# A hybrid decoder layer: products of split weights against plain fp32 products in 32-column groups

**Profile.** The page is one execution under the profiler, slowest core; times in us unless marked ns, Lnnn a source line. Parts: engine busy times, 40 slices in busy tenths (PEclk is TensorE's granted clock), DMA queues, the critical chain, the costliest instruction groups (busy, mean ns, idle before and its releaser), DMA issues.

```text
span 385.3 us, 4897 instructions; the slowest of 8 cores (382.6 to 385.3 us)
## 1 busy us (share of the span) xinstructions
PE 366.2 (95%) x1770; PEld 249.3 (65%) x1770; DVE 304.4 (79%) x447; ACT 245.1 (64%) x318; POOL 45.4 (12%) x78
## 2 busy tenths in 40 slices
PE   7999999999999999999999989987999999989994
PEld 4988686867778887758668668643655666545331
DVE  0665987769897804898889887999999999999721
ACT  3465653778685607778777958765667887867311
POOL 1010003050505000500403203020000000000000
PEclk9999999999999999999999999998998999999998
DMA  7996495633637121638349468788899999999971
GB/s 213 312 262 236 124 292 164 204 106 111 218 109 220 30 79 30 204 110 313 124 160 351 134 239 293 236 268 286 270 310 339 350 352 340 350 340 300 315 258 27
DMA packets 13383, 86.47 MB, mean 224 GB/s; under 512 B 1496, under 2 KB 2152, under 8 KB 3375
## 3 DMA queue, kind: packets, MB, share of 16 engines
q1 hardware_dynamic: 12649, 85.63, 68.1%
q10 hardware_dynamic: 710, 0.53, 0.5%
HBM read 85.36 MB, written 0.26 MB: 222 GB/s over the span
## 4 chain that ended last, share of the span: by engine, by line
PE 48%; DVE 40%; issue 5%; ACT 4%; POOL 0%; ACTq 0%; DVEq 0%; POOLq 0%
DVE w_lo L881 21%; PE bank L1318 7%; PE bank L1313 6%; PE bank L1314 6%; PE bank L1579 5%; PE bank L1388 5%; PE bank L1392 5%; PE bank L1389 5%; DVE u_c L1237 3%; PE bank L1296 3%; DVE xc L1016 2%; ACT w_hi L553 2%; DVE l L1040 1%; PE bank L1442 1%; DVE u_c L1228 1%
## 5 line engine op out<-in xcount | busy, mean ns | idle before, releaser
L881 DVE TENSOR_TENSOR w_lo<-w_raw,w_hi 128x2048 fp32r<-128x2048 f32 x66 | 149.3, 2285 | 12.6 <-ACT w_hi L553 12.5
L553 ACT ACTIVATE w_hi<-w_raw 128x2048 fp32r<-128x2048 f32 x63 | 118.9, 1908 | 2.2 <-PE bank L1318 2.2
L1313 PE MATMUL bank<-w_hi,h_hi 128*66 128x512 f32 (+1 forms) x144 | 57.8, 401 | 0.0
L1314 PE MATMUL bank<-w_hi,h_lo 128*66 128x512 f32 (+1 forms) x144 | 56.6, 393 | 0.0
L1388 PE MATMUL bank<-h_hi,w_hi 128*128 128x512 f32 x128 | 51.3, 401 | 0.0
L1389 PE MATMUL bank<-h_lo,w_hi 128*128 128x512 f32 x128 | 50.4, 394 | 0.0
L1318 PE MATMUL bank<-w_lo,h_hi 128*66 128x512 f32 (+1 forms) x144 | 39.4, 396 | 1.5 <-DVE w_lo L881 1.5
L1313 PE MATMUL bank<-w_hi,g_hi 128*66 128x512 f32 x88 | 35.5, 403 | 0.3 <-issue 0.3
L1314 PE MATMUL bank<-w_hi,g_lo 128*66 128x512 f32 x88 | 35.3, 401 | 0.0
L1392 PE MATMUL bank<-h_hi,w_lo 128*128 128x512 f32 x128 | 32.4, 395 | 0.0
L1318 PEld LDWEIGHTS bank<-w_lo,h_hi 128*66 128x66 f32 (+1 forms) x144 | 22.6, 160 | 13.0 <-DVE w_lo L881 3.4
(11 more groups left out here) (190 smaller groups left out, 548.4 us busy)
## 6 DMA issues: line engine op xcount, KB each, us to landing
w_raw<-weights_dram SPq DMA_DIRECT2D x77, 1024.0 KB, 7.4
x_in<-x_dram SPq DMA_DIRECT2D x4, 512.0 KB, 10.8
lru_w<-lru_w_dram SPq DMA_DIRECT2D x1, 1024.0 KB, 19.8
v_own<-v_tm ACTq DMA_DIRECT2D x2, 132.0 KB
x<-x_dram SPq DMA_DIRECT2D x1, 264.0 KB
g_post<-gains_dram SPq DMA_DIRECT2D x1, 264.0 KB
g_pref<-gains_dram SPq DMA_DIRECT2D x1, 264.0 KB
valid<-there_dram SPq DMA_DIRECT2D x1, 256.0 KB, 21.2
```

The costliest lines, as they stand in the source:

```text
L553: A(w_hi[PART_SLOT[n]][:, :], w_raw[RAW_SLOT[n]][:, :], ACT.Copy).then_inc(hi_ready, 1)
L881: V.tensor_tensor(w_lo[PART_SLOT[n]][:, :], w_raw[RAW_SLOT[n]][:, :], w_hi[PART_SLOT[n]][:, :].bitcast(F32), ALU.subtract).then_inc(lo_rea ...
L1313: MM(psum, xh, part_of(w_hi, n, k), start=first, stop=False)
L1314: return MM(psum, xl, part_of(w_hi, n, k), start=False, stop=False)
```

**Old kernel.**

| | before |
|---|---|
| time, median of 3 runs | 388.4 us |
| time of the profiled execution | 387.02 us |
| its span on the slowest core | 385.3 us (382.6 to 385.3 us on the 8 cores) |
| PE busy | 366.2 us (95%) |
| weight loads (PEld) busy | 249.3 us (65%) |
| DVE busy | 304.4 us (79%), of it 149.3 us in 66 `w_lo` |
| ACT busy | 245.1 us (64%), of it 118.9 us in 63 `w_hi` |
| read from HBM | 85.36 MB, 222 GB/s over the span |
| chain of work that ended last | PE 48%, DVE 40%, issue 5%, ACT 4% |

**Computes.**

```python
h = rmsnorm(x, norm_pre_mix)                       # (512, 1024)
xa, ga, q, fz, vi, og, gate_a, gate_b = split(h @ w_in, 8)      # 8 x 1024 columns
xa = causal_dwconv(xa, conv_a_w, conv_a_b)         # 4 taps
ya = rg_lru(xa, ...) * gelu(ga)                    # two 128x128 block products per head, a scan over tokens
ob = rmsnorm_per_head(hgrn2(q, fz, vi, lb)) * hg_norm_g
yb = ob * silu(og)
mix = sigmoid(gate_a) * (ya @ w_branch_a) + sigmoid(gate_b) * (yb @ w_branch_b)
x = x + rmsnorm(mix @ w_out, norm_post_mix)
up = causal_dwconv(rmsnorm(x, norm_pre_ffn) @ w_up, conv_f_w, conv_f_b)   # 5632 columns, 3 taps
u_gate, u_val = split(up, 2)
x = x + rmsnorm((gelu(u_gate) * u_val) @ w_down, norm_post_ffn)
```

**Patch.** The splits of weights and activations are gone, and with them `w_hi`, `w_lo` and all their buffers. All matmuls read fp32 operands, the weights straight from the slot in which they landed. The ring has 14 slots from the start and takes in two more areas later. The products for v, fz, xa and the gates are cut into four matmuls with 32 columns of weights each (the stationary operand), which write rows 0, 32, 64 and 96 of one bank.

For own tokens two tiles, which are the two column halves of one weight matrix, are worked on together. `own_rounds` puts 32 own tokens by 512 columns into each of the four groups; `halo_rounds` multiplies the first 32 of the 66 tokens by 256 columns in each group, and only the 2 halo tokens of it are used. The order of the tiles becomes pairwise, the transposes after it work on the new layout, and the norm over a head is made with channels as rows: one matmul with a matrix of ones per head sums the squares.

```diff
-RING, MORE_RING = 4, 8
-PARTS = 3
+Q = 32
+RING = 14
...
-            def over_hi(psum, n, xh, xl, k, first):
-
-                MM(psum, xh, part_of(w_hi, n, k), start=first, stop=False)
-                return MM(psum, xl, part_of(w_hi, n, k), start=False, stop=False)
-
-            def over_lo(psum, n, xh, k, last):
-
-                return MM(psum, xh, part_of(w_lo, n, k), start=False, stop=last)
-
-            def half_tile(psum, n, xh, xl, k0, first, last):
-
-                hi_landed(n)
-                for k in range(KT):
-                    over_hi(psum, n, xh(k0 + k), xl(k0 + k), k, first and k == 0)
-                lo_landed(n)
-                for k in range(KT):
-                    ins = over_lo(psum, n, xh(k0 + k), k, last and k == KT - 1)
-                return ins.then_inc(tile_done, 1)
...
+            def own_rounds(tiles, x, k0, acc, first, last, blocks=range(KT)):
+
+                for k in blocks:
+                    for q in range(4):
+                        t = HALO + Q * (q % 2)
+                        ins = MM(acc[Q * q:Q * q + Q, :], x[:, k0 + k, t:t + Q],
+                                 w_raw[RAW_SLOT[tiles[q // 2]]][:, HALF * k:HALF * k + HALF],
+                                 start=first and k == 0, stop=last and k == KT - 1, skip_group_check=True)
+                return ins
+
+            def halo_rounds(tiles, x, k0, acc, first, last, blocks=range(KT)):
+
+                for k in blocks:
+                    for q in range(4):
+                        c = HALF * k + QUART * (q % 2)
+                        ins = MM(acc[Q * q:Q * q + Q, :], x[:, k0 + k, 0:Q],
+                                 w_raw[RAW_SLOT[tiles[q // 2]]][:, c:c + QUART],
+                                 start=first and k == 0, stop=last and k == KT - 1, skip_group_check=True)
+                return ins
...
             def over_tokens(psum, j, part):
 
                 n = TILE[f"P{j}"]
-
-                def part_of(parts, k):
-                    c = D * part + P * k
-                    return parts[PART_SLOT[n]][:, c:c + P]
-
-                hi_landed(n)
+                raw_landed(n)
                 for k in range(KD):
-                    MM(psum, part_of(w_hi, k), h_hi[:, k, :], start=k == 0, stop=False)
-                    MM(psum, part_of(w_hi, k), h_lo[:, k, :], start=False, stop=False)
-                lo_landed(n)
-                for k in range(KD):
-                    ins = MM(psum, part_of(w_lo, k), h_hi[:, k, :], start=False, stop=k == KD - 1)
+                    for c in range(4):
+                        col0 = D * part + P * k + Q * c
+                        ins = MM(psum[Q * c:Q * c + Q, :], w_raw[RAW_SLOT[n]][:, col0:col0 + Q], h_fm[:, k, :],
+                                 start=k == 0, stop=k == KD - 1, skip_group_check=True)
                 return ins
...
-                    hi, lo = lru_hi[:, j, g, :], lru_lo[:, j, g, :]
-                    MM(bank[b][:, :], hi, xc_hi[:, :], start=True, stop=False)
-                    MM(bank[b][:, :], hi, xc_lo[:, :], start=False, stop=False)
-                    MM(bank[b][:, :], lo, xc_hi[:, :], start=False, stop=True).then_inc(gates_done, 1)
+                    for c in range(4):
+                        rows = slice(Q * c, Q * c + Q)
+                        ins = MM(bank[b][rows, :], lru_w[:, j, g, rows], xc[j % 2][:, :], start=True, stop=True,
+                                 skip_group_check=True)
+                    ins.then_inc(gates_done, 1)
```

More of the change, by code:

```diff
@@ L39, with pair, up_pair @@
 LAST = PRE - (NT - 1) * P
-COLS = 64
 HALF = D // 2
+QUART = D // 4
 KT = 4
 WT = KT * HALF
-RING, MORE_RING = 4, 8
-PARTS = 3
-SLOTS = [["ga0"], ["q1"], ["ga1"], ["v1"], ["og0", "gA0"], ["og1", "gA1"], ["gB0", "gB1"], []]
+Q = 32
+RING = 14
+SLOTS = [["gaa", "gab"], ["oga"], ["ogb"], ["gAa"], ["gAb"], ["gBa"], ["gBb"], []]
 N_UPG = 2 * FF // HALF
[L51 to L56, removed]
+PAIRS = N_UPG // 2
+def pair(half):
+    return [f"{half[:-1]}{c}{half[-1]}" for c in range(2)]
+def up_pair(p, h):
+    return [f"up{2 * p + c}{h}" for c in range(2)]
+TILES = ["v0a", "v0b", "v1a", "v1b"] + pair("qa") + pair("qb")
+for _j, _fill in enumerate(SLOTS):
+    TILES += [f"P{_j}"]
+    for _f in _fill:
+        TILES += pair(_f)
+for _f in ("zaa", "zba", "zab", "zbb", "outa", "outb"):
+    TILES += pair(_f)
+for _p in range(PAIRS):
+    TILES += up_pair(_p, "a") + up_pair(_p, "b")
+TILES += [f"up{N_UPG - 1}a", f"up{N_UPG - 1}b"]
 TILES += [f"down{g}" for g in range(N_UPG)]
@@ L59 @@
 N_TILES = len(TILES)
+LOAD = [TILE[_n] for _n in ("v0a", "v0b", "v1a", "v1b", "P0")]
+LOAD += [_n for _n in range(N_TILES) if _n not in LOAD]
 HPC = 11
@@ L73, with place_raw @@
 GELU_S = 0.7978845608028654
[L76 to L98, removed]
+R_V, R_LRU = RING, RING + 1
+MORE_RING = RING + 2
+JOIN = {R_V: "gA1a", R_LRU: "za1a"}
+def place_raw():
+    free = [(-2, s) for s in range(RING)] + [(TILE[name], s) for s, name in JOIN.items()]
+    slot, prior, arrival, last, count = {}, {}, {}, {}, {}
+    for n in LOAD:
+        free.sort()
+        s = free.pop(0)[1]
+        slot[n], prior[n] = s, last.get(s, -1)
+        count[s] = count.get(s, 0) + 1
+        arrival[n], last[s] = 16 * count[s], n
+        free.append((n, s))
+    return slot, prior, arrival
+RAW_SLOT, RAW_PRIOR, ARRIVAL = place_raw()
+READS = [f"v{g}.{t}" for g in range(2) for t in range(NT)] + ["q", "q~", "qT0", "qT1", "ga", "ga~", "gaT0", "gaT1",
+         "og", "og~", "ogT0", "ogT1", "gA", "gA~", "gB", "gB~"]
+READ = {n: i + 1 for i, n in enumerate(READS)}
+TURNS = ["q", "ga", "og"]
+TURN_BANKS = {"q": (6, 7), "ga": (2, 3), "og": (2, 3)}
 def layer(nc, x, mask_in, wts, par, lru, gains, out):
@@ L176, in layer @@
         x_in = at("x_in", [P, NT, D], F32, off_v)
[L177 to L180, removed]
+        res, res_end = over(off_v + WT * 4)
+        x_own = res("x_own", [P, HALF])
+        x_halo = res("x_halo", [P, QUART])
+        g_post = res("g_post", [P, HALF + QUART])
+        g_pref = res("g_pref", [P, HALF + QUART])
         g_postf = res("g_postf", [P, HALF])
-        x1_own = at("x1_own", [P, HALF], F32, off_v + 2 * size([P, D]))
         off_vo = top[0]
         v_own = new("v_own", [P, D])
+        assert res_end[0] <= top[0]
         junk = at("junk", [P, D], F32, off_vo)
[L188 to L205, removed]
+        h_own = h_fm[:, :, PRE:T]
+        off_st = top[0]
+        st = new("st", [P, HALF + QUART])
+        sig_a = new("sig_a", [P, HALF + QUART])
+        sig_b = st
         q_fm = new("q_fm", [P, HEADS, M])
         ga_fm = new("ga_fm", [P, HEADS, M])
+        ga_t = new("ga_t", [P, HEADS, M])
+        sil = new("sil", [P, HEADS, M])
+        og_fm = ga_t
+        start, start_end = over(off_st)
+        h_tm = [start(f"h_tm{s}", [P, D]) for s in range(2)]
+        assert start_end[0] <= top[0]
+        off_y = top[0]
+        o_f = new("o_f", [P, HEADS, M])
+        o_rs = new("o_rs", [P, HEADS, M])
+        ya, yb = ga_fm, sil
+        o_sq = new("o_sq", [P, M])
         off_t = top[0]
@@ L397, in hcol @@
             return hc[:, j, c:c + 1]
[L400 to L422, removed]
+        ALL_CONSTS = 11
         @block.sync
@@ L646, in gates, with evacuate_turned @@
+            def evacuate_turned(w, dst):
+                act.wait_ge(turned, TURNS.index(w) + 1)
+                for c, b in enumerate(TURN_BANKS[w]):
+                    A(dst[:, KT * c:KT * c + KT, :].rearrange("p a b -> p (a b)"), bank[b][:, 0:KT * M], ACT.Copy)\
+                        .then_inc(own_read, 1)
             def gates(j):
@@ L696, in _, with o_root @@
+            def o_root(b):
+                act.wait_ge(o_ln, KT * b + KT)
+                four = o_rs[:, KT * b:KT * b + KT, :].rearrange("p a b -> p (a b)")
+                A(four, four, ACT.Exp, scale=-0.5).then_inc(o_exp, 1)
+            all_heads = lambda t: t[:, :, :].rearrange("p a b -> p (a b)")
             act.wait_ge(h_scaled, 2 * 2)
             v_tile(0, 0)
-            turn_hi(2)
-            split_hi(TILE["q0a"])
+            turn_a(2)
             v_tile(0, 1)
-            turn_hi(3)
+            turn_a(3)
@@ L712, in _ @@
+            for t in range(NT):
+                v_tile(1, t)
+            v_end(1)
             for j in range(HEADS):
[L713 to L722 removed]
+                if j == 1:
+                    evacuate("ga", st, ACT.Copy)
+                elif j == 3:
+                    evacuate("og", st, ACT.Copy)
+                elif j == 5:
+                    evacuate("gA", sig_a, ACT.Sigmoid)
+                elif j == 7:
+                    evacuate("gB", sig_b, ACT.Sigmoid)
@@ L813, in _ @@
[L813 to L823 removed]
+            o_log(HEADS - 1)
@@ L825, in gelu @@
+            nc.scalar.preload_act_table(ACT.Gelu_apprx_tanh)
             def gelu(g):
@@ L866, in _ @@
+            act.wait_ge(x1_rs, 2)
+            for p in range(PAIRS + 1):
+                up_out(p)
+                first_tap(2 * p)
```

(109 more changed lines are left out.)

1032 lines of the change are left out of this document (401 added, 631 removed).

**Forecast.** PE was taken to bound the kernel nearly everywhere, so the price of a product counts: 388 + 39 + 4 + 4 - 7 - 8 = 420 us, lowered to 416 us, 8 times in 10 between 397 and 432.

**Effect.** Run time went up by 2.7%.

The change made the kernel slower: 399.1 us against 388.4 us (medians of 3 executions each), a ratio of 1.0274 with a 95% interval of 1.0250 to 1.0297. In a later round it took 398.95 against 388.12 us (medians of 3 and 7 executions), a ratio of 1.0267 (1.0209 to 1.0325). The forecast of 416 us had the sign right and was 17 us too high. Executions in which some cores were granted a clearly lower clock than the others are left out of the comparisons, and where a round had hardly any other, its cores 0 to 3 alone are compared.

What follows compares the result with a forecast made beforehand.

Steps and rivals of the forecast that it cites:

- +39 us on this cost: v, fz, xa and gates: 208 blocks each grow by 0.187 us, from 0.69 to 0.877 us, together +39 us.
- the step for the own tokens: Own-token blocks of two tiles: 1.38 us becomes 0.877 us plus the halo round; over 108 blocks -7 to +12, taken +4.
- The upper bound: Own tokens: +12 us over 108 blocks if halo records run like the state product's short ones, 8 x 0.077 = 0.62 us.
- The price before: Own tokens in the kernel before: a block of two tiles cost 6 x 0.23 = 1.38 us.
- Small matmuls and transposes: More small transposes and the sums of squares were to add about 4 us.
- 7 back: PE idles 9.4 us from 250 to 365 us; 7 expected back as the waits for split tiles go.
- some 8 us: A leaner start and shorter stage borders were to save some 8 us.
- the freed VectorE and ScalarE are worth nothing otherwise: Beyond the recovered waits, DVE's and ACT's freed time was worth nothing, since neither ends the waits.
- The 4 us taken off at the end: The sum of 420 us was lowered to 416, since the halo may go at full pace.
- The strongest way to the other side: Four 32-column matmuls hide loads and waits, a block costs no more than three fp32r matmuls: near 375 us; faster by over 2%: 0.09.

**Why the prediction was right in sign and wrong in size.**

The main cause of the slower kernel is the price of the wide products, those for v, fz, xa and the gates. A block of 128x128 by 512 cost 0.705 us as three fp32r matmuls and costs 0.871 us as fp32 in four column groups; 208 of them add 34.4 us. Two runs show that this is the cause. With these products put back at three full-width fp32r matmuls (on one fixed pair of operands, without the splits) and all else as in the change, the kernel took 366.2 us beside 399.0 us. With only these products made fp32 in the kernel before it took 429.7 us beside 387.8 us. The prediction put +39 us on this cost, from 0.877 us for fp32 and 0.69 us for the split product. The fp32 price was right to 1%, and that four groups of 32 columns cost what two of 64 do was right. The split price was taken a little low, since the steps from start to start average 0.235 us over the kernel and not 0.23.

What failed is the step for the own tokens, a block of two tiles with its halo round, which the prediction put as "Over 108 blocks that is -7 to +12 us; I take +4". They gained 14.7 us by the count of the two traces, so this term was off by 18.7 us, and the true value lay outside its own bounds. Two parts of it were wrong. The price after was 1.324 us a block where +4 us stands for 1.417, which is 10 us over 108 blocks: the halo round, taken at 0.44 to 0.62 us, costs 0.445 us, as records of 256 columns in four groups start 56 ns apart. The upper bound came from the state product, whose records in two groups of 64 columns start 73 ns apart, and it doesn't carry over to four groups; in the change even 128-column records in four groups start 31 ns apart. The price before was read off a steady stretch as 1.38 us, where the count over the kernel gives 1.460 us, and that is the other 8.6 us: 3.2 us of it fell into the two stretches in which the granted clock stood at 1.2 GHz, 2.3 us are matmuls after which PE stopped, and the rest is small delays all along.

So not all of the gain is the packing of few rows into column groups. With the splits cut to an eighth and nothing else changed, the same split own products took 151.8 instead of 158.6 us on one core: some 6 to 7 of the 14.7 us are waits and clock, and some 8 us the packing (an estimate from these figures). No run changed the own products alone.

The other misses are smaller. Small matmuls and transposes were taken as +4 us and are +9.7. The sums of squares are 2.2 us of it, and others cost more in their new place or shape: the product of `q_pre` with the state, a full-width fp32 matmul of 66 columns, starts 158 ns before the next matmul, where the kernel before had 69 ns with other shapes. Part of this comes from the column groups around them. With the wide products at full width instead of in groups this product has 117 ns, and the one of `att` with the values 86 instead of 137 ns. With only the wide products put into groups in the kernel before, its unchanged 330 small matmuls took 33.2 instead of 29.4 us. Why they do was not tested.

The recovered time was a little better than foretold: "7 back" and "some 8 us" make 15, and 9.3 us of idle time and 8.1 us of matmuls that only keep the clock up make 17.4. With the splits cut to an eighth the kernel before became 13.4 us shorter, and its time without PE busy fell by 8.2 us on one core, so it is right that waits for the split tiles were most of the idle time to be had. The clock-keeping matmuls fell by 1.0 us only in that run; their 8.1 us come from the leaner order (24 of them for 80). It was too strong to say that the freed VectorE and ScalarE are worth nothing otherwise: the waits for `w_lo` stand at 6.1 us, but the shorter splits also took out pauses that no wait line names.

Term by term the sum of the prediction, 420 us, was too high by 4.5 us for the wide products, 18.7 for the own tokens and 2.4 for the recovered time, and too low by 5.7 for the small matmuls; the other 1 us is rounding and the time outside the span. The 4 us taken off at the end, for a halo at full pace, made up for part of the second. So apart from the own tokens the misses nearly cancel, and that they cancel is luck.

The strongest way to the other side, that four groups overlap so well that a block falls to the price of three fp32r matmuls, did not come. With one full-width matmul in place of the four, a core at full clock had 113.7 us for the 128 blocks of fz and xa beside 113.0: the four groups hid nothing that the one matmul exposed. Four fp32r matmuls in a row, at the steady step of 0.23 us, would be 0.92 us (an estimate from the trace of the kernel before), and an fp32 block is at 0.871, near to four and far from three at 0.69. The Trainium skill, in "FP8 and Floating Point Precision", section "TensorE Precision Notes", says that true fp32 is four passes through the array (high and low parts in all four pairs); these prices agree with it. So a wide fp32 block costs 1.24 times the split one, and the 34 us that this adds outweigh the 22 us that the rest of the change was worth (388.1 us less the 366.2 us measured with the split price).

**What to carry to other kernels.**

Where TensorE is the limit, compare the ways to multiply by the time from start to start over the whole stage, pauses included, and not by the records' length or by a steady stretch alone. A plain fp32 block cost 0.87 to 0.88 us in each of the three cuts measured here (four groups of 32 columns, two of 64, one of 128), so the three-product split at 0.705 us is cheaper as long as its preparation keeps up. With few rows the sides came out the other way: for 64 own tokens and a halo of 2, fp32 in packed groups took 1.324 us where the split took 1.46, or 1.41 with its waits out of the way. Here the best of both may be the mixture measured at 366 us, if the splits for v, fz, xa and gates can be made on the engines that the rest of the change set free; that kernel, with real splits, was not tried.

**What the runs showed that was not expected.**

With whole 128-column fp32 products on all 8 cores the granted clock fell in every one of 15 executions, on at least two cores, to a mean under 0.93. In one of them core 0 had a granted clock of 0.81 between 110 and 230 us, and a line that takes 113.7 us at full clock took 130.5 us. Its cause can't be seen in PE's own row, since PE is busy 100% of that window with the groups as well. The same products in four 32-column groups ran at a mean of 0.996 to 0.999 on all cores in 6 of 9 executions; the other three fell as well, so the groups do not rule it out. The price per block is the same, but in those 6 the kernel took 399 us, where the other never ended below 425 us. The chips and rounds were not all the same, so the counts are an observation and no measured effect of known size. Nor did the fall always come during the wide products: core 2 of that execution kept 1.00 from 75 to 330 us, through all heads, and had 0.82 only from 330 to 400 us, in products that both kernels share.

The Trainium skill, in "TensorE: Matmul & The Clock Gate", section "Seeing it yourself", describes a limit on peak current that takes a whole die to 13/16 of the clock. The level of 0.81 agrees with it. That a whole die goes together does not: cores 0 and 1 had a mean of 0.924, cores 2 and 3 of the same die 0.964, and cores 4 and 5 0.997 and 0.996 beside 0.925 and 0.927 on 6 and 7, so here it went by pairs of cores. Why the clock fell less often with four narrow matmuls side by side than with one wide one was not tested.
